# A decoder block in float32 on eight cores: up map in 64-column products, down map in three pieces, a third pair of conv banks, and waits for the first chunk transfers

### What does this kernel compute?

```python
def layer(x):                      # x: (1, 1024, 1024), float32
    h = rmsnorm(x, norm1_g)
    q, k, v, conv_in, gate_logits = split(h @ w_in)          # 1024 | 256 | 256 | 2048 | 2048 columns
    y_attn = sliding_window_sink_attention(q, k, v) @ w_attn_out   # window 128, 16 heads, 4 kv heads
    a, gt = split(conv_in)
    y = causal_depthwise_conv(a * sigmoid(gt), conv_w, 31) + conv_b
    y_conv = silu(layernorm(y)) @ w_conv_out
    g = sigmoid(gate_logits + gate_b)
    x = x + (g[:, 0] * y_attn + g[:, 1] * y_conv) @ w_out
    hn = rmsnorm(x, norm2_g)
    return x + square(relu(hn @ w_up)) @ w_down              # w_up: 1024 x 4096, w_down: 4096 x 1024
```

### Which lines change?

- Up map: each product of 128 x 128 stationary weights becomes two of 64 columns, one into the lower and one into the upper 64 partitions of the same PSUM columns.
- Down map: pieces of 512, 256 and 256 columns in banks 6, 7 and 5, instead of two of 512; each output step waits for its own piece.
- Conv blocks: three pairs of banks (4, 6, 2) instead of two; block c waits for the GLU of block c - 3. The query map waits for the GLU of block 5 before it writes bank 2 or 3.
- The variance product of the layer norm comes after the first attention-output chunk, not after the last gate chunk.
- SyncE waits for the second early transfer before chunk 1, for the gate half of conv block 0 before the far x and chunk 2, for conv block 0 before chunk 3, and for the gate half of block 1 before chunk 4.

```diff
+OUT_BANKS = (6, 7, 5)
+CONV_BANK = (4, 6, 2, 4, 6, 2, 4, 6)
...
             sp.dma_start(w_raw[0][:, CHUNK // 2:], wts[0][:, CHUNK // 2:]).then_inc(s_landed[0], 16)
+            sp.wait_ge(s_second, 16)
             for i in range(1, N_CHUNKS):
                 if i == 2:
+                    sp.wait_ge(s_gt0, 1)
                     sp.dma_start(x_far[:, :, :], x_rest).then_inc(s_far, 16)
+                if i == 3:
+                    sp.wait_ge(s_used, 1)
+                if i == 4:
+                    sp.wait_ge(s_gt0, 2)
...
-                if c >= 2:
-                    pe.wait_ge(s_glu, c - 1)
+                if c >= 3:
+                    pe.wait_ge(s_glu, c - 2)
...
-                        mm = pe.matmul(ps[:, 4 + 2 * (c % 2) + s, 0:CONV_IN], w[:, s, k, :], rhs,
+                        mm = pe.matmul(ps[:, CONV_BANK[c] + s, 0:CONV_IN], w[:, s, k, :], rhs,
...
-                        mm = pe.matmul(ps[:, g % 4, b * P:(b + 1) * P], w[:, k4, b * P:(b + 1) * P], hn_tr[:, k, :],
-                                       start=k == 0 and b == 0, stop=k == KC - 1 and b == 3)
+                        for e in range(2):
+                            c0 = b * P + e * HD
+                            mm = pe.matmul(ps[e * HD:(e + 1) * HD, g % 4, b * P:(b + 1) * P], w[:, k4, c0:c0 + HD],
+                                           hn_tr[:, k, :], start=k == 0 and b == 0, stop=k == KC - 1 and b == 3)
...
-                for h in range(2):
+                for cols, bank in zip(OUT_PIECES, OUT_BANKS):
                     for e in range(2):
-                        mm = pe.matmul(ps[:, 6 + h, :], a_tr[:, 2 * d + e, :], w[:, e, half(h)],
+                        mm = pe.matmul(ps[:, bank, 0:cols.stop - cols.start], a_tr[:, 2 * d + e, :], w[:, e, cols],
                                        start=d == 0 and e == 0, stop=last and e == 1)
...
                 if kind == "q":
+                    if n % 2 == 0:
+                        pe.wait_ge(s_glu, KC - 2)
...
-                    if n == 7:
-                        channel_mean(7, s_sqsum, s_var)
...
                     whole_chunk(i, kh, [(h, alltok)], o_tr)
+                    if n == 0:
+                        channel_mean(7, s_sqsum, s_var)
...
-                dve.wait_ge(s_used, N_CHUNKS + cols.start // HN)
-                dve.scalar_tensor_tensor(out=x2[:, cols], in0=ps[:, 6:8, :].rearrange("p b n -> p (b n)")[:, cols],
+                dve.wait_ge(s_used, N_CHUNKS + n)
+                dve.scalar_tensor_tensor(out=x2[:, cols], in0=ps[:, bank, 0:cols.stop - cols.start],
```

More of the change, by code:

```diff
@@ L641, in conv_tanh @@
                     act.wait_ge(s_glu, c - 1)
-                act.activation(glu_tanh[c % 2][:, :], ps[:, 4 + 2 * (c % 2), 0:CONV_IN], ACT.Tanh, scale=0.5).then_inc(s_tanh, 1)
+                act.activation(glu_tanh[c % 2][:, :], ps[:, CONV_BANK[c], 0:CONV_IN], ACT.Tanh, scale=0.5).then_inc(s_tanh, 1)
             def conv_tap0(c):
@@ L888, in scale_gate @@
                 dve.wait_ge(s_gt0, c + 1)
-                dve.tensor_tensor(gt_scaled[c][:, :], ps[:, 4 + 2 * c, 0:CONV_IN], x_rs[:, HALO:2 * P],
+                dve.tensor_tensor(gt_scaled[c][:, :], ps[:, CONV_BANK[c], 0:CONV_IN], x_rs[:, HALO:2 * P],
                                   ALU.mult).then_inc(s_gtn, 1)
@@ L911, in make_glu @@
                     dve.scalar_tensor_tensor(out=glu[:, c, :], in0=glu_tanh[c][:, :], scalar=1.0,
-                                             in1=ps[:, 5 + 2 * c, 0:CONV_IN], op0=ALU.add, op1=ALU.mult).then_inc(s_glu0, 1)
+                                             in1=ps[:, CONV_BANK[c] + 1, 0:CONV_IN], op0=ALU.add, op1=ALU.mult).then_inc(s_glu0, 1)
                     dve.wait_ge(s_glu0, c + 1)
@@ L916, in make_glu @@
                 dve.scalar_tensor_tensor(out=glu[:, c, :], in0=glu_tanh[c % 2][:, :], scalar=1.0,
-                                         in1=ps[:, 5 + 2 * (c % 2), 0:CONV_IN], op0=ALU.add, op1=ALU.mult).then_inc(s_glu, 1)
+                                         in1=ps[:, CONV_BANK[c] + 1, 0:CONV_IN], op0=ALU.add, op1=ALU.mult).then_inc(s_glu, 1)
             def sum_products(i):
@@ L1156, in _ @@
                     invert_sums(n + 1)
-            for cols in OUT_PIECES:
-                dve.wait_ge(s_used, N_CHUNKS + cols.start // HN)
-                dve.scalar_tensor_tensor(out=x2[:, cols], in0=ps[:, 6:8, :].rearrange("p b n -> p (b n)")[:, cols],
+            for n, (cols, bank) in enumerate(zip(OUT_PIECES, OUT_BANKS)):
+                dve.wait_ge(s_used, N_CHUNKS + n)
+                dve.scalar_tensor_tensor(out=x2[:, cols], in0=ps[:, bank, 0:cols.stop - cols.start],
                                          scalar=stat[:, 7:8], in1=x2[:, cols],
```

### What did one profiled run look like?

How to read it: one execution, slowest core, us unless ns; L and a number is a source line. 1 busy time by engine, 2 the same in 40 slices (tenths; PEclk the granted TensorE clock), 3 DMA queues, 4 the chain that set the end, 5 groups by cost and what they waited for, 6 DMA issues and landing times.

```text
span 278.9 us, 3327 instructions; the slowest of 8 cores (272.9 to 278.9 us)
## 1 busy us (share of the span) xinstructions
PE 268.3 (96%) x1272; PEld 177.0 (63%) x1272; DVE 111.2 (40%) x341; ACT 84.3 (30%) x205; POOL 7.5 (3%) x22
## 2 busy tenths in 40 slices
PE   5599989999999999999999999999999999999995
PEld 5599974445965544434444489999999744444441
DVE  0467878789999996592011000101010100000002
ACT  2135777943678782444000031101010100000000
POOL 2002022000000000000000000000000000000000
PEclk9869999999999999999999999999999999999999
DMA  6999999928999999999999999999798992000002
GB/s 158 240 331 333 342 312 309 330 93 270 308 304 356 341 343 353 337 349 341 345 342 347 315 342 333 361 322 317 295 286 288 289 345 88 0 0 0 0 2 75
DMA packets 10671, 72.80 MB, mean 261 GB/s; under 512 B 1184, under 2 KB 1440, under 8 KB 2208
## 3 DMA queue, kind: packets, MB, share of 16 engines
q1 hardware_dynamic: 10368, 71.35, 76.4%
q10 hardware_dynamic: 288, 1.25, 1.3%
HBM read 72.07 MB, written 0.52 MB: 260 GB/s over the span
## 4 chain that ended last, share of the span: by engine, by line
PE 88%; DMA 4%; DVE 3%; ACT 2%; issue 1%; SPq 0%; DVEq 0%; ACTq 0%
PE ps L354 34%; PE ps L499 21%; PE ps L512 20%; PE ps L399 6%; DMA w_raw<-wts 4%; DVE y L940 2%; PE ps L383 2%; PE ps L436 2%; PE ps L465 1%; PE ps L450 1%; ACT prods L669 1%; DVE y_sum L1039 1%; ACT L642 0%; ACT y_sq L739 0%; PE ps L485 0%
## 5 line engine op out<-in xcount | busy, mean ns | idle before, releaser
L499 PEld LDWEIGHTS ps<-hn_tr,w_raw 128*128 128x128 f32 x512 | 57.4, 192 | 0.5 <-issue 0.5
L499 PE MATMUL ps<-hn_tr,w_raw 128*128 128x128 f32 x512 | 57.5, 275 | 0.0
L354 PE MATMUL ps<-w_raw,h_t 128*128 128x512 f32 x128 | 57.1, 598 | 0.0
L512 PE MATMUL ps<-w_raw,a_tr 128*128 128x512 f32 x128 | 55.1, 592 | 0.0
L940 DVE SCALAR_TENSOR_TENSOR y<-glu,early,y 128x128 f32<-128x128 f32 x180 | 51.3, 359 | 0.4 <-ACT y L650 0.4
L512 PEld LDWEIGHTS ps<-w_raw,a_tr 128*128 128x128 f32 x128 | 24.2, 190 | 30.1 <-issue 30.1
L354 PEld LDWEIGHTS ps<-w_raw,h_t 128*128 128x128 f32 x128 | 23.6, 190 | 28.8 <-issue 28.5
L399 PE MATMUL ps<-h_t,w_raw 128*128 128x158 f32 x192 | 26.7, 298 | 0.8 <-DVE glu L916 0.8
L399 PEld LDWEIGHTS ps<-h_t,w_raw 128*128 128x128 f32 x192 | 26.0, 190 | 1.5 <-issue 1.5
L1088 DVE TENSOR_TENSOR a_tr<-ps,a_pos 128x512 f32<-128x512 f32 x8 | 5.5, 692 | 47.3 <-ACT a_pos L781 47.3
L1161 DVE SCALAR_TENSOR_TENSOR x<-ps,stat,x 128x256 f32<-128x256 f32 (+1 forms) x3 | 1.6, 569 | 52.9 <-PE ps L512 52.9
(11 more groups left out here) (135 smaller groups left out, 181.6 us busy)
## 6 DMA issues: line engine op xcount, KB each, us to landing
w_raw<-wts SPq DMA_DIRECT2D x65, 1024.0 KB, 14.8
row<-rows ACTq DMA_DIRECT2D x1, 1096.0 KB, 13.3
early<-x_early SPq DMA_DIRECT2D x1, 733.5 KB, 8.0
early<-x_early SPq DMA_DIRECT2D x1, 576.0 KB, 6.0
w_raw<-wts SPq DMA_DIRECT2D x1, 512.0 KB, 10.9
x_own<-x SPq DMA_DIRECT2D x1, 512.0 KB, 4.7
x_far<-x_rest SPq DMA_DIRECT2D x1, 392.0 KB, 13.9
out<-x SPq DMA_DIRECT2D x1, 256.0 KB, 2.0
```

The costliest lines, as they stand in the source:

```text
L354: mm = pe.matmul(ps[:, b, :], lhs[:, k, t], w[:, k4, :], start=k == 0, stop=k == KC - 1)
L499: mm = pe.matmul(ps[:, g % 4, b * P:(b + 1) * P], w[:, k4, b * P:(b + 1) * P], hn_tr[:, k, :], start=k == 0 and b == 0, stop=k == KC - 1 a ...
L512: mm = pe.matmul(ps[:, 6 + h, :], a_tr[:, 2 * d + e, :], w[:, e, half(h)], start=d == 0 and e == 0, stop=last and e == 1)
```

### What were the times without the change?

| what | value |
|---|---|
| time, median of 3 runs | 279.76 us (279.72 to 280.81) |
| profiled execution, its own time | 280.44 us |
| span of its slowest core (1) | 278.9 us |
| spans of the eight cores | 273.1, 278.9, 276.5, 276.3, 276.5, 276.3, 272.9, 278.0 us |
| TensorE busy (matmul) | 268.3 us, 96% |
| TensorE busy (weight load, overlaps) | 177.0 us, 63% |
| VectorE, ScalarE, GpSimd busy | 111.2, 84.3, 7.5 us |
| mean granted clock of core 1 | 0.986 |
| moved by DMA | 72.80 MB, 261 GB/s |

### What did the forecast say?

TensorE, busy 96% of the span, was taken as the bound. Terms 1.6 + 0.6 + 0.84 + 0.53 + 0.4 + 1.2 - 0.3 = 4.9 us, some lost to another core becoming slowest, gave 275.4 us, range 272.5 to 279.3 us.

### What happened to the run time?

The kernel now needs 0.7% less time.

| | before | after |
|---|---|---|
| time, median | 279.77 us | 278.27 us |
| ratio, 95% interval | | 0.993 (0.9902 to 0.9958) |
| profiled execution, its own time | 280.44 us | 277.68 us |
| span of its slowest core | 278.9 us (core 1) | 276.1 us (core 5) |
| spans of the eight cores | 272.9 to 278.9 us | 272.8 to 276.1 us |

The change is 0.7% faster, about 2.0 us (0.007 x 279.77), where 4.4 us were forecast. Ratios leave out executions in which the cores of one die ran at a lower clock.

The account below looks back on a forecast made before the run.

Parts of the forecast that it names:

- Start: Chunk 0's second half: holding chunk 1 back lands it sooner, 1.6 us for the wait and 0.6 us for the clock.
- when chunks are still well ahead of use: Chunk transfers at the start: SyncE's later waits were said to come while chunks are well ahead; no size given.
- Slow clock: Eight products after the wait for chunk 0's second half ran at the lower clock; some of it saved, 0.6 us.
- Third pair of conv banks: Before conv block 5: a third pair of banks removes TensorE's wait, 0.84 us.
- Variance product moved: Layer norm's variance product: moving it removes 0.53 us.
- Last residual steps: Kernel's end: one of two residual steps, together 0.88 us, moves under the last down products, 0.4 us.
- Down map in three pieces: Down map: 64 more instructions at an estimated 5 ns each lose 0.3 us.
- Up map in 64-column halves: Up map: loads and products of the halves overlap, so streaming alone paces it; 2% of 57 us, 1.2 us.
- the forecast's way to a slower kernel: Up map: halves' loads don't overlap, 1,024 instructions 63 ns apart, 7.3 us more, near 282.5 us; slower given 0.10.

### Why the forecast had the direction right and the size wrong

**Main cause of the measured outcome.** The kernel became 2.0 us faster because the stages from the key/value map on take 1.7 us less: 237.8 us to the end of the span, now 236.1 us. Of that, 0.8 us is the moved variance product, 0.6 us the up map, 0.45 us the end of the kernel, less 0.16 us for the finer down map. The start gave next to nothing: in the profiled executions the key/value map starts 1.1 us earlier on the slowest core, and on the average of the eight 0.4 us later (38.6 us, before 38.2). The forecast of 4.4 us failed mainly at the pacing, SyncE's new waits before chunks 1 to 4: the whole change took 277.79 us and the same kernel without those waits 276.47 us on one chip, so the pacing costs 1.3 us where 2.2 us of gain were put down for it. A smaller miss is the up map, 0.6 us where 1.2 us were forecast.

**Start, forecast 1.6 us for the wait and 0.6 us for the clock: this step failed.** It took the wait for chunk 0's second half, 1.66 us on one core, as won once chunk 1 no longer competed with it. That half did come sooner: its issue-to-landing time went from 10.9 to 8.9 us on the slowest cores, four cores of eight waited for it before (1.23 to 1.92 us), and only one did after, 0.24 us. But the forecast did not follow chunk 1. SyncE issued it at 9.36 us and not at 2.1 us, and the first product that needs it started at 16.28 us, 6.9 us after the issue. The eight products left of conv block 0 (11.71 to 14.29 us) cover only a part of that, so TensorE waited 0.35 to 1.99 us for chunk 1 and 0.78 to 2.49 us for chunk 2 on the eight cores. All waits for chunks 0 to 2 together are 2.5 us for a core on average in a profiled execution with the pacing and 0.7 us in one without it, on one chip. For a 1 MB transfer issued by GpSimd the Trainium skill (DMA: Bandwidth & Descriptors, Anatomy of one DMA — SWDGE (gpsimd) path) has a fit of about 2.0 us plus the bytes at 436 GB/s, which makes an estimate of 4.4 us; this one was issued by SyncE with the eight cores reading at once, and the 6.9 us measured decide. With the first of the new waits kept and the three later ones out, the ratio stayed at 0.996 (0.9936 to 0.9984) beside 0.9945 for all four and 0.9887 (0.9854 to 0.9919) for none, so the wait before chunk 1 is enough to do the harm. The forecast's sentence that the later waits come "when chunks are still well ahead of use" was wrong at chunk 2, which every core waited for.

**Slow clock, part of the same step.** No saving is shown. On the slowest core the stretch at half clock is shorter after (about 3.4 us, with a granted clock of 0.50 between 8 and 10 us, where it was about 6.8 us). But five of eight cores had such a stretch after and four before, and the mean granted clock of the eight is 0.996 in both. On one core in a repeat the 32 instructions behind a wait of 2.96 us for chunk 1 took 6.24 us where 4.46 is usual, so a new wait can bring its own slow stretch; it does not always, as behind a wait of 3.15 us with the first new wait alone they took 4.58 us.

**Third pair of conv banks, forecast 0.84 us: true of the slowest core before, but not additive.** Before, seven of eight cores waited 0.51 to 0.84 us for the GLU ahead of conv block 5, and none does after. Yet with the pacing alone, and two pairs of banks, only one core still waited, 0.2 us: TensorE had already lost that time waiting for chunks, and the GLU was ready when it came. The two terms were added as if they were independent. Without the pacing the banks do seem to pay: the key/value map starts 0.9 to 1.6 us earlier with three pairs than with two, by the means of two profiled executions each. The banks alone were not tried.

**Variance product moved, forecast 0.53 us: 0.80 us.** The wait of 0.53 us is gone, and the product itself takes 0.22 us behind other work instead of 0.49 us. The move was not tried alone, but both kernels that leave it out, the one with the pacing alone and the one with the up map alone, still show the 0.49 us.

**Last residual steps, forecast 0.4 us: 0.45 us.** From the last product to the end of the span it is 2.85 us (276.1 - 273.25) instead of 3.30 us (278.9 - 275.60). Read from the two traces, not tried alone.

**Down map in three pieces, forecast 0.3 us lost: 0.16 us.** The stage takes 55.30 us instead of 54.95 us, but more than half of that is not the finer pieces: with the up map alone changed, the down map's 128 instructions already take 55.14 us. The 64 more instructions add 0.16 us, 2.5 ns each; the 5 ns of the forecast had no row behind them.

**Up map in 64-column halves, forecast 1.2 us: 0.6 us.** The stage itself takes 0.97 us less by the same count of work: 3.57 + 53.60 us before, 3.65 + 52.55 us after, but the transposes amid it take 0.15 us more and the down map behind it 0.19 us more. A pair of halves takes 109.5 ns (52.55 us over 480 pairs) where one product of 128 columns took 111.7 ns. With this part alone in the kernel the same 52.55, 0.59 and 55.14 us stand in the trace, so they belong to it, and the ratio to the kernel before is 0.9949 (0.9932 to 0.9966). Had each half-width instruction taken its own turn at 63 ns, the stage would have grown, which was the forecast's way to a slower kernel; it did not come. (The forecast put that way near 282.5 us by adding 7.3 us to a forecast that already held the 1.2 us of gain; without that gain it is 283.9 us.)

The forecast was right that the products of the two halves overlap. At the 429 ns that 512 streamed columns take in the down map (54.95 us over 128), 128 columns take about 107 ns, an estimate: two halves one after the other would need 214 ns, and the pair takes 109.5. What it added, that the loads of the halves overlap too so that streaming alone sets the pace, is not shown. The load of 64 columns is 55 ns shorter than that of 128 (137 and 192 ns), so two loads of 64 columns one behind the other would fill 110 ns, which fits 109.5 ns as well as the streaming does, and no run separated the load from the product. The Trainium skill (TensorE: Matmul & The Clock Gate, LDWEIGHTS) has P / 1.2 ns for P columns, 53 ns for 64; the trace agrees in this difference, while the loads as recorded last longer.

**Sum.** The terms behind the start were forecast at 1.83 us (0.53 + 0.4 + 1.2 - 0.3) and measured 1.7 us (0.80 + 0.45 + 0.63 - 0.16); that they come so close is partly luck, as the up map gave half and the variance product half as much again. With the 0.84 us of the banks the forecast had 2.67 us without the start. The change without its pacing was 2.8 us faster than the kernel before on one chip (276.47 beside 279.3) and 2.25 us on another (276.63 beside 278.88); the ratios give 3.2 and 2.1 us. So the other terms fit together, and the miss is the pacing.

### What carries over to other kernels?

When a transfer is held back so that an earlier one lands sooner, work out when the held one lands as well: issue time after the wait plus its own issue-to-landing time, against the work left to cover it. Terms that all shorten the way to one later point (here the start of the key/value map) are not to be added before asking whether a wait that one of them removes is still there once another has delayed the engine. When a stage is made of finer instructions, look at the stage behind it too: here the unchanged down map took 0.19 us more. Judge start-up changes on all cores, since the slowest core of one profile shows only one case.

### What did the runs show of the hardware?

- Pairs of 64-column float32 products into the two partition halves of a bank run at 109.5 ns for a pair, although that is 960 matmul and 960 load instructions in 52.55 us. The cost shows at the borders: the four instructions of the transposes amid them take 0.59 us where they took 0.44, and the unchanged down map behind them 55.14 to 55.15 us where it took 54.95, on every core.
- With SyncE idle from 2.06 to 9.36 us the DMA engines fell to 20% busy and 55 GB/s from 10 to 12 us, and the full rate came back at 12 us (360 GB/s from 12 to 14 us). What was missed was not made up before the next two chunks were due: TensorE waited 1.99 and 1.66 us for them.
- The start differs among cores and executions of one kernel: the key/value map starts anywhere between 35.16 and 41.10 us on the eight cores of one profile before, and all later stages keep that offset (237.8 us to the end on core 0 as on core 1).
